# Pair-contiguous input, query and key projections first, and VectorE pre-additions ahead of the sums over partitions, in a two-layer decoder trunk on eight cores

**Profile.** How to read it: one execution, slowest core, us unless ns; L and a number is a source line. 1 busy time by engine, 2 the same in 40 slices (tenths; PEclk the granted TensorE clock), 3 DMA queues, 4 the chain that set the end, 5 groups by cost and what they waited for, 6 DMA issues and landing times.

```text
span 3848.6 us, 64083 instructions; the slowest of 8 cores (3839.3 to 3848.6 us)
## 1 busy us (share of the span) xinstructions
PE 3762.8 (98%) x22589; PEld 1904.0 (49%) x23008; DVE 1965.5 (51%) x3959; ACT 1588.5 (41%) x2398; POOL 470.4 (12%) x873
## 2 busy tenths in 40 slices
PE   7999999999999999999999999999999999999998
PEld 5555444444655544444465554444446555444443
DVE  5665454444466445444566645543454664553435
ACT  5775441113476454111457645311134764531113
POOL 1222000000022200001011220000101222000000
PEclk9999999999999999999999999999999999999999
DMA  6216302223122621323441261122311126112222
GB/s 141 33 29 95 60 14 39 39 39 47 23 33 41 103 38 20 62 39 49 103 127 33 44 103 33 23 39 39 57 21 32 25 49 107 23 28 39 39 44 88
DMA packets 128787, 196.24 MB, mean 51 GB/s; under 512 B 45152, under 2 KB 49760, under 8 KB 128480
## 3 DMA queue, kind: packets, MB, share of 16 engines
q0 software_dynamic: 78336, 142.64, 24.0%
q1 hardware_dynamic: 49856, 48.43, 4.7%
q10 hardware_dynamic: 288, 1.05, 0.1%
HBM read 309.51 MB, written 16.78 MB: 85 GB/s over the span
## 4 chain that ended last, share of the span: by engine, by line
PE 93%; DVE 2%; DMA 2%; issue 1%; ACT 1%; SPq 0%; POOL 0%; DVEq 0%; ACTq 0%; POOLq 0%
PE pp L752 58%; PE pp L812 7%; PE pp L895 6%; PE pp L876 6%; PE pp L917 5%; PE pp L791 3%; PE pp L773 2%; PE pp L763 2%; PE pp L838 1%; DMA U<-pos 1%; PE pp L861 1%; PE pp L883 1%; PE pp L848 1%; DMA bX<-memT 1%; ACT E L1044 0%
## 5 line engine op out<-in xcount | busy, mean ns | idle before, releaser
L752 PE MATMUL pp<-bX,wb 128*128 128x512 bf16 x6430 | 1451.4, 379 | 25.0 <-DVE bC L1212 6.4
L752 PEld LDWEIGHTS pp<-bX,wb 128*128 128x128 bf16 x6656 | 639.3, 98 | 751.8 <-issue 28.0
L1272 DVE TENSOR_TENSOR hT<-pp,hT 128x512 f32<-128x512 f32 x768 | 526.1, 690 | 719.3 <-PE pp L752 576.9
L1114 ACT ACTIVATE E<-pp 128x512 f32<-128x512 f32 x512 | 305.5, 597 | 1228.4 <-PE pp L752 1224.7
L752 PE MATMUL pp<-bA,wb 128*128 128x512 bf16 x3478 | 785.9, 380 | 15.4 <-DVE bC L1212 8.2
L1297 DVE TENSOR_TENSOR bA<-E 128x512 bf16<-128x512 f32 x512 | 353.6, 692 | 491.7 <-ACT E L1114 491.5
L1044 ACT ACTIVATE E<-pp 128x1024 bf16<-128x1024 f32 (+1 forms) x576 | 530.8, 974 | 174.4 <-PE pp L791 173.9
L679 POOL DMA_DIRECT2D wb<-wst x512 | 275.1, 539 | 2635.0 <-PE pp L752 1875.3
L752 PEld LDWEIGHTS pp<-bA,wb 128*128 128x128 bf16 x3584 | 348.4, 98 | 418.3 <-issue 11.5
L812 PEld LDWEIGHTS pp<-bV,E 128*128 128x128 bf16 x4352 | 272.4, 98 | 165.4 <-issue 99.8
L812 PE MATMUL pp<-bV,E 128*128 128x129 bf16 x4352 | 341.7, 222 | 4.2 <-DVE bC L1212 2.6
(11 more groups left out here) (104 smaller groups left out, 2377.6 us busy)
## 6 DMA issues: line engine op xcount, KB each, us to landing
wb<-wst POOLq DMA_DIRECT2D x512, 256.0 KB, 4.0
outT<-hT SPq DMA_DIRECT2D x32, 512.0 KB, 3.0
hT<-xT SPq DMA_DIRECT2D x30, 512.0 KB, 8.4
bC<-wst POOLq DMA_DIRECT2D x32, 256.0 KB, 10.9
bX<-memT SPq DMA_DIRECT2D x4, 1024.0 KB, 9.0
bV<-xT SPq DMA_DIRECT2D x4, 512.0 KB, 8.5
hT<-xT ACTq DMA_DIRECT2D x2, 512.0 KB, 9.5
bA<-obw SPq DMA_TRANSPOSE x64, 2.5
```

Of the source, the lines that this page charges most:

```text
L752: mm = t_.matmul(out, lhsT=wt[:, k, :], rhs=rhs(k), start=(k == 0), stop=(k == KC - 1))
L1114: a_.activation(out=relu(j), in_=ps[b], func=AF.Relu).then_inc(*copied.at((kind, key)))
L1272: v.tensor_tensor(out=hcol(ci, t), in0=ps[b], in1=hcol(ci, t), op=ALU.add).then_inc(*added.at((kind, key)))
```

**Old kernel.**

| | before |
|---|---|
| time, median of 2 runs | 3852.37 us (3850.05 to 3854.69) |
| time of the profiled execution | 3849.72 us |
| its span on the slowest core (all: 3839.3 to 3848.6) | 3848.6 us |
| PE busy | 3762.8 us (98%), 22589 matmuls |
| VectorE (DVE) busy | 1965.5 us (51%) |
| ScalarE (ACT) busy | 1588.5 us (41%) |
| GpSimd (POOL) busy | 470.4 us (12%) |
| granted TensorE clock, mean of each core | 0.997 to 0.999 |
| chain of work that ended last | PE 93%, DVE 2%, DMA 2% |

**Reference program.**

```python
def rms_norm(x, g, eps=NORM_EPS):
    xf = x.astype(jnp.float32)
    y = xf * lax.rsqrt(jnp.mean(xf * xf, axis=-1, keepdims=True) + eps)
    return (y * g.astype(jnp.float32)).astype(x.dtype)

def cross_attention(xn, memn, w_q, w_kv, w_o):
    ...
    s = jnp.einsum('bshd,bmhd->bhsm', q, k).astype(jnp.float32) * (X_HEAD_DIM ** -0.5)
    p = jax.nn.softmax(s, axis=-1)
    o = jnp.einsum('bhsm,bmhd->bshd', p.astype(v.dtype), v).reshape(bsz, seq, D_MODEL)
    return o @ w_o

def reference(...):      # x: (16, 2048, 1024) f32, 2 layers, 4 differential heads, feed-forward width 4096
    memn = rms_norm(mem, mem_norm_g)
    h = x
    for l in range(DEPTH):
        proj = rms_norm(h, norm_mix_g[l]) @ w_in[l]
        ...              # differential attention on q, k, v; gated convolution on the other three parts
        h = h + jnp.concatenate([attn_out, conv_out], axis=-1) @ w_mix_out[l]
        h = h + cross_attention(rms_norm(h, norm_x_g[l]), memn, w_xq[l], w_xkv[l], w_xo[l])
        f = jnp.square(jax.nn.relu(rms_norm(h, norm_ffn_g[l]) @ w_ff1[l]))
        h = h + f @ w_ff2[l]
    return rms_norm(h, final_g)
```

**Patch.** The input and output arrays lie in DRAM so that each transfer of two channel groups (512 KB) is one contiguous block. All input transfers are issued by the SyncE queue; the first weight chunk waits for the second pair of the first tile, the second chunk for the fourth pair. In each column tile the two projections of queries and keys come ahead of the four of values, and each of their matmuls waits for its own normalised channel group instead of the last one.

For 46 of the norms (all but the four first-layer input norms of each sequence and the last tile of the final norm) VectorE adds the squares of groups 0, 1 to those of 2, 3 and of 4, 5 to 6, 7, in bf16, two instructions over 128x1024 elements, and the total takes 4 matmuls instead of 8. For each of the 64 (tile, head) pairs of cross-attention VectorE adds the two halves of the exponentials into `e2`, one instruction over 128x512, and the total takes 1 matmul instead of 2. Several totals and normals come some items later. In the attention stage the taps of the convolution come ahead of the output blocks in the background work, and the squares of the memory two slots later.

```diff
 LAST = [u + 1 == len(UNITS) or UNITS[u][:2] != UNITS[u + 1][:2] for u in range(len(UNITS))]
+def folded(name):
+
+    s, l, what, t = name
+    if what == "mix":
+        return l > 0
+    return what != "fin" or t < NT - 1
+
+
 class Plan:
...
         p.rows += 1
         spread[name] = p.rows % 2
         p.add("total", name, p.ring(lo, hi), p.rows % 2)
+
+    def fold(name, halves=(0, 1)):
+        if folded(name):
+            p.add("fold", name, halves)
     def normal(name, ks):
         for k in ks:
...
             for t in range(NT):
                 if l == 0 and t == NT - 1:
                     conv_first(8, 0, 8)
-                groups = [("v", (s, l, hh, t), base + W_V + hh) for hh in range(4)]
-                groups += [("qk", (s, l, 0, which, t), base + W_QK + which) for which in range(2)]
+                groups = [("qk", (s, l, 0, which, t), base + W_QK + which) for which in range(2)]
+                groups += [("v", (s, l, hh, t), base + W_V + hh) for hh in range(4)]
                 for n, (kind, key, c) in enumerate(groups):
                     if first and t + 1 < NT:
                         if n == 0:
...
                     if first and t == 2 and n == 4:
                         p.add("lambda")
                         p.add("sines", 0, range(NT))
+                    if l and t == 0 and n == 2:
+                        fold(nm("mix", 3))
                     if l and t == 0 and n == 3:
                         total(nm("mix", 3))
                         normal(nm("mix", 3), range(KC))
...
             def background(slot, free):
-                for work in (blocks, taps, turns):
+                for work in (taps, blocks, turns):
                     while work and work[0][0] <= slot and work[0][1] <= free + 0.3:
                         _, cost, item = work.popleft()
                         p.add(*item)
...
                     block_end(slot, u + 1)
                 if slot and fill[slot - 1][0] == "conv_u":
                     p.add("tap", fill[slot - 1][1])
-                if n_conv <= slot < n_conv + 4:
-                    p.add("mem_squares", s, l, slot - n_conv)
-                if slot == n_conv + 6:
+                if n_conv + 2 <= slot < n_conv + 6:
+                    p.add("mem_squares", s, l, slot - n_conv - 2)
+                if slot == n_conv + 7:
                     p.rows += 1
                     p.add("mem_total", s, l, 7, p.rows % 2)
                 if slot >= n_conv + 8:
...
             kv(0)
             gemm("mix", (s, l, 0, 2), base + W_MIX, False, 4, 8)
             gemm("mix", (s, l, 1, 2), base + W_MIX + 1, False, 4, 8)
+            fold(nm("x", 0))
             kv(1)
             squares(nm("x", 1))
             total(nm("x", 0), 4, 8)
             gemm("mix", (s, l, 0, 3), base + W_MIX, True, 4, 8)
             gemm("mix", (s, l, 1, 3), base + W_MIX + 1, True, 4, 8)
             normal(nm("x", 0), range(0, 4))
+            fold(nm("x", 1), (0,))
             kv(2)
             wqk(0)
-            total(nm("x", 1), 4, 8)
+            fold(nm("x", 1), (1,))
             mix2(2)
             normal(nm("x", 0), range(4, 8))
             kv(3)
+            total(nm("x", 1), 4, 8)
             wqk(1)
             mix2(3)
             normal(nm("x", 1), range(0, 4))
...
                     squares(nm("x", 2), range(6, 8))
                 if c == 1:
                     xtotal(1, 3)
+                if c == 2:
+                    fold(nm("x", 2), (1,))
+                if c == 4:
                     total(nm("x", 2), 4, 8)
                 if c < 4:
                     squares(nm("x", 3), range(2 * c, 2 * c + 2))
-                if 2 <= c < 6:
-                    normal(nm("x", 2), range(2 * c - 4, 2 * c - 2))
-                if c == 5:
-                    total(nm("x", 3), 4, 8)
-                if c > 5:
-                    normal(nm("x", 3), range(2 * c - 12, 2 * c - 10))
+                if c >= 4:
+                    normal(nm("x", 2), range(2 * c - 8, 2 * c - 6))
+                if c in (3, 6):
+                    fold(nm("x", 3), (c // 6,))
             for t in range(2, NT):
                 for hh in range(4):
                     xscores(t, hh)
                     if hh:
                         xtotal(t, hh - 1)
-                    if t == 2 and hh < 2:
-                        normal(nm("x", 3), range(2 * hh + 4, 2 * hh + 6))
+                    if t == 2 and hh == 0:
+                        total(nm("x", 3), 4, 8)
+                    if t == 2 and hh:
+                        normal(nm("x", 3), range(3 * hh - 3, min(3 * hh, KC)))
                     if hh == 0:
                         squares(nm("ffn", t - 2))
+                    if hh == 1:
+                        fold(nm("ffn", t - 2))
                     if hh == 2:
                         total(nm("ffn", t - 2), 4, 8)
                     xout(t - 1, 2 * hh)
...
                     p.relus += 1
                     gemm("f1", (s, l, blk, ci, t, p.relus % 4), tail + 16 * blk + ci, t == 3)
                     if blk == 0 and n < 4:
-                        normal(nm("ffn", 2), (4 + n,))
-                    if blk == 0 and n == 4:
+                        if n < 3:
+                            normal(nm("ffn", 2), (2 + 2 * n, 3 + 2 * n))
+                    if blk == 0 and n in (2, 4):
+                        fold(nm("ffn", 3), (n // 4,))
+                    if blk == 0 and n == 6:
                         total(nm("ffn", 3))
-                    if blk == 0 and 4 <= n < 8:
-                        normal(nm("ffn", 3), (2 * n - 8, 2 * n - 7))
+                    if blk == 0 and 6 <= n < 10:
+                        normal(nm("ffn", 3), (2 * n - 12, 2 * n - 11))
                     if blk == 1 and l == DEPTH - 1 and s + 1 < NSEQ:
                         if n % 8 == 4:
                             p.add("angles", s + 1, n // 8)
...
         cols = lambda t: slice(t * TC, t * TC + TC)
         hcol = lambda k, t: hT[:, t * KC + k, :]
         hpair = lambda j, t: hT[:, t * KC + 2 * j:t * KC + 2 * j + 2, :]
-        xpair = lambda s, j, t: xT[s, t, :, 2 * j:2 * j + 2, :]
+        xpair = lambda s, j, t: xT[s, t, j]
         gain = lambda c, k: cst[:, c + k:c + k + 1]
         O3 = Ost[:, 0:1032].rearrange("p (n c) -> p n c", c=129)
         pair = lambda t, n: t.rearrange("p (c q) -> p c q", c=2)[:, :, 0:n]
...
             for g in range(n_chunk):
                 free_after.setdefault(plan.freed_at[g], []).append(g + NSLOT)
             for g in range(NSLOT):
-                if g == 1:
-                    for j in range(KC // 2):
-                        w.wait_ge(*h_in[0][j].of(0))
+                if g < 2:
+                    w.wait_ge(*h_in[0][2 * g + 1].of(0))
                 if g == 6:
                     w.wait_ge(*h_in[2][KC // 2 - 1].of(0))
                 weights(g)
...
                     if last:
                         grp.value[("chunk", g)] = grp.count
-            def dense(kind, key, b, chunk, rhs, event):
+            def dense(kind, key, b, chunk, rhs, event, made=None):
                 out = bank(b, event, (kind, key))
                 wt = weights(chunk[0])
                 for k in range(KC):
+                    if made:
+                        w.wait_ge(*made(k))
                     mm = t_.matmul(out, lhsT=wt[:, k, :], rhs=rhs(k), start=(k == 0), stop=(k == KC - 1))
                 used(mm, (kind, key), chunk)
@@ -758,9 +790,10 @@
                 if kind == "total":
                     name, b, f = a
                     out = bank(b, a_step, name)
-                    for k in range(KC):
-                        w.wait_ge(*squared.of((name, k)))
-                        mm = t_.matmul(out, lhsT=onesD[:], rhs=bX[:, k, cols(scratch(name))], start=(k == 0), stop=(k == KC - 1))
+                    ks = (0, 1, 4, 5) if folded(name) else range(KC)
+                    for k in ks:
+                        w.wait_ge(*paired.of((name, k // 4)) if folded(name) else squared.of((name, k)))
+                        mm = t_.matmul(out, lhsT=onesD[:], rhs=bX[:, k, cols(scratch(name))], start=(k == 0), stop=(k == ks[-1]))
                     mm.then_inc(*grp.at(("total", name)))
                 elif kind == "v":
                     key, b, chunk = a
@@ -775,7 +808,7 @@
                     used(mm, ("v", key), chunk)
                 elif kind == "qk":
                     key, b, chunk = a
-                    dense(kind, key, b, chunk, lambda k: bX[:, k, cols(key[4])], copied)
+                    dense(kind, key, b, chunk, lambda k: bX[:, k, cols(key[4])], copied, lambda k: xn.of(((key[0], key[1], "mix", key[4]), k)))
                 elif kind in ("conv_h", "conv_u", "conv_c"):
                     key, b, chunk = a
                     dense(kind, key, b, chunk, lambda k: bX[:, k, cols(key[3])], copied if kind == "conv_h" else mult)
...
                 elif kind == "x_total":
                     s, l, t, hh, b = a
```

(53 more changed lines are left out.)

**After the run.** Slower: a run takes 1.4% more time than it did.

The changed kernel is slower: 1.0139 times the kernel before, with a 95% interval of 1.0125 to 1.0153, about 3903 us against 3850. (The median over all its executions, 3975 us, contains some in which one half of the chip ran at a lower clock; it is not used here.) The profiled execution took 3901.78 us.

What follows compares the result with a forecast made beforehand. TensorE, busy for 98% of the span, was taken to bound the kernel. 3852.4 - 53.6 (matmuls) - 4 (start) + 3 (new waits) - 1 (taps first) = 3797 us, range 3786 to 3810.

Steps and rivals of the forecast that it cites:

- 1 us back: Attention background work: the taps of the convolution going first were to gain 1 us.
- 248 x 0.216 = 53.6 us: Norm and cross-attention totals: 248 matmuls fewer on TensorE, 0.216 us each, all on the path, were to save 53.6 us.
- new waits: Cross-attention: the chain from exponential to multiplication grows by 0.5 us, covering one or two output groups per tile end; 3 us lost.
- mean load of 51%: VectorE, busy 51%, was to take some 120 us of additions, off the path where totals come later by as much.
- The prediction's own way to a slower kernel: Cross-attention: in-order VectorE stands for each exponential, so TensorE waits 1.2 us at 64 heads; 77 us, about 3874 us.
- a gain of 4 us: Start: query groups following the normals one by one, 1.5 us, and the contiguous first tile, perhaps 1; summed as 4 us.

**Why the prediction was wrong.**

**The main cause: one reordered line.** Putting the taps of the convolution ahead of the output blocks of attention (one block is one head's output for one tile) in the background work cost 62 us. With that line alone put back in the changed kernel the span went from 3900.7 to 3838.3 us; with that line alone put into the kernel before, the time became 1.0167 times as long, 3914 us. TensorE's waits for the transposed attention output were 55.8 us in eight waits with it and 2.0 us without. The prediction booked this line as "1 us back", a gain, and gave it no cost. That is the step that failed: it didn't follow what the blocks feed. The waits for the convolution that the line was to relieve were 14.6 us in all, and they did fall, to 4.7. A block of the last head goes through join, squares, root on GpSimd, weighing and a transpose before the mixing projection may start, so at the end of the stage it has a deadline. In the trace the weighing moved from 288.5 to 296.8 us; its transpose, issued behind the load of the memory tokens, took some 5.5 us, and TensorE waited 6.1 us; VectorE, which takes its items in order, held the next block's join behind an addition that needed the stopped TensorE, and TensorE waited 7.2 us again. How much of the first wait is that load's was not tested; with the blocks first the transpose comes ahead of the load again.

**The clock added to it.** Over the eight cores the granted clock from 300 to 345 us was 0.96 to 1.00 before, 0.80 to 0.90 after, and 0.98 to 1.00 with the blocks put back. After each of the eight waits for the transposes (5.9 to 8.6 us) and the four of 4.4 us at the cross-attention scores TensorE ran for a while at the lower of its two levels (1.2 instead of 2.4 GHz): four matmuls took 1.87 us where they otherwise take 1.03, and 16 took 5.30 to 6.49 us instead of 3.62. Shorter waits did it only at times: one of 2.67 us, once in each pass of the kernel with the blocks first and the totals earlier, was followed by 32 matmuls in 7.07 us in two passes, the full pace, and in 8.76 and 8.30 us in the others. Over the span the mean granted clock fell from 0.998 to 0.988. 0.010 x 3900 = 39 us is an upper estimate of what that cost, since the clock was low during waits too (0.71 from 313 to 320 us, with TensorE idle). The balance gives some 32 us, also an estimate: TensorE's listed waits rose by 74.2 us (52.1 to 126.3), 53.6 us of matmuls went, and the span rose by 52.1. The Trainium skill, TensorE: Matmul & The Clock Gate, Part 1, says that "the default state is throttled, and activity releases the throttle"; by that rule a wait can be paid twice, and the trace agrees: with the blocks first the mean clock was 0.994 to 0.996, and with the two tiles' waits gone as well 0.998 to 0.999. The prediction gave no price to the clock after a wait.

**The removed matmuls were counted right, and part of them couldn't be had.** 248 x 0.216 = 53.6 us was the term. With the blocks first and additions in all but the third and fourth column tile of cross-attention, the kernel ran in 3806.4 us of span, 42.2 below before: 38 x 4 x 0.2165 = 32.9 and 64 x 0.2165 = 13.9 us, 46.8 together. Of the 4.6 us that are missing, 2.1 are a later start on the slowest core (first attention scores at 95.06 against 92.97 us); the rest was not traced, and between the medians of the eight cores the gain is 39.4 us. Additions for these 38 norms alone brought 31.4 of the 32.9 us. In the two other tiles they brought a loss in both placements that were tried: late totals made the scores wait 22.4 us in all, early totals made the totals wait 18.8 us, some 17 of them there. The prediction allowed 3 us for "new waits" in cross-attention and judged VectorE by its mean load of 51%; here VectorE was busy for 11.1 of the 11.8 us ahead of the scores. With early totals the load wasn't all of it: an addition stood in VectorE's list behind a multiplication that itself waited for ScalarE. The earlier totals took 11.6 us off, and leaving the additions out there another 20.3: 31.9 us, the second term that was mis-sized. An addition placed ahead of that multiplication, or any other placement, was not tried.

The stretch ahead of the scores of the third tile in the first pass, and the one behind it, in the changed kernel (columns: stretch, length, busy us of PE, PEld, VectorE, ScalarE, GpSimd, then the granted clock, share of the DMA engines, GB/s):

```profile
457.00:468.80 11.80, 7.49 (x35) 3.14 (x33) 11.14 (x18) 3.47 (x7) 0.00 (x0) 1.00 0.00 0
468.80:476.00 7.20, 7.15 (x26) 2.97 (x27) 0.43 (x1) 1.66 (x3) 0.00 (x0) 0.76 0.00 0
```

The prediction's own way to a slower kernel, a wait of 1.2 us at each of the 64 heads of cross-attention and 3874 us, did not come about, though the time was slower still: the 64 totals of cross-attention, each a single matmul that needs an addition, waited 0.0 us in the changed kernel.

**The start gained little.** Forecast was a gain of 4 us. On the slowest core of each kernel the first attention scores came at 92.97 us before and at 94.37 us after; over the eight cores they came at 92.9 to 95.2 us (median 93.4) before and 88.2 to 94.4 (median 91.6) after, a gain of 1.7 us between the medians. With the blocks put back, which leaves the start as it is, they came at 90.9 to 95.2 (median 94.1), so even that gain is no larger than the scatter. On the slowest core the first projection did begin at 17.88 instead of 23.52 us:

```profile
17.88 5.99 PE L784 MATMUL pp<-bX,wb 128*128 128x512 bf16 x16 [3.92 <-DVE bX L1206]
...
30.03 1.95 PE L806 MATMUL pp<-wb,bX 128*128 128x128 bf16 x32 [0.87 <-DMA wb<-wst]
...
34.39 1.95 PE L806 MATMUL pp<-wb,bX 128*128 128x128 bf16 x32 [2.42 <-DMA wb<-wst]
...
53.36 4.34 PE L784 MATMUL pp<-bX,wb 128*128 128x512 bf16 x12 [3.65 <-issue]
```

There those 5.6 us were given back in waits for weight chunks (0.87 and 2.42 us) and in one of 3.65 us that the profile lays to nothing; it stands in the same query group on all eight cores, 1.31 to 3.65 us long, and its cause stays open. The start was not tried alone.

**The sum.** +62.4 (order), +31.9 (the two tiles), -42.2 (the rest, the start included) = +52.1 us, from 3848.6 to 3900.7. The terms are the steps between the spans of four kernels (3900.7, 3838.3, 3806.4, 3848.6), so they add up by themselves.

**What to carry to other kernels.**

Before reordering work that "fits anywhere", follow each queue to its last consumer: the item that feeds a long chain (VectorE, GpSimd, a transpose, TensorE) has a deadline at the end of its stage, and a wait for it costs the idle time and, after every wait of 4.4 us and more seen here, a stretch at half clock. Work moved from TensorE to VectorE must be priced by VectorE's load in each stretch and by what stands ahead of it in VectorE's list, not by the mean load over the span. And a bundle of changes should be timed apart: here one line cost more than the 42 us that the sound part gained.

**What the runs showed of the hardware.**

- An in-place bf16 addition over 128x1024 took 685 ns on VectorE, where the multiplication of a bf16 tile of that size by an f32 factor (128x512 of it, read twice) took 1224 ns, 1.8 times as long. An addition of 128x512 took 426 ns.
- The granted clock of one stretch after two waits of 6 and 7 us was 0.85 for 45 us, although TensorE was busy in 34 of these; without the two waits it was 0.97 (before) and 1.00 (blocks put back).
- The same wait was not always followed by the lower clock: after 2.67 us of idling 32 matmuls of 512 columns took 7.07 us in two passes and 8.76 and 8.30 us in two others of one execution.
- The transpose of the first block landed some 5.5 us after its weighing had ended (297.9 to 303.4 us), the second 2.7 us after (317.3 to 320.1). A 1 MB load of the memory tokens had been issued at 295.4. The Trainium skill, Trainium Kernel Development and Optimization, Key Constraints, says that DMAs from the Sync, Scalar and GpSimd queues run on the same 16 DMA engines and interleave; the two times do not contradict that, but both the load and the transposes came from the same queue here, and no run took the load away.
